# Squares of thirteen norms added up by accumulating transfers ahead of the column sums, and w_down in groups of 3, 3, 4, 4, 4, 4

## What was changed

Of the sixteen norms n1 to n4, eleven (`WHOLE`) have the squares of chunks 0 to 5 written in float32, two chunks to a tile (`sqf`); three accumulating transfers, issued by GpSimd one after the other, add the second tile to the first, the third to the first, and the first to the bfloat16 squares of chunks 6 and 7 (`add`). TensorE then sums 2 chunks instead of 8. Two norms (`HALF`) add chunks 0 to 3 in this way to the squares of chunks 4 and 5, by two transfers, and TensorE sums 4. n2 of tile 3 and n4 of tiles 2 and 3 keep eight sums. The sum and what follows it come later in the list of steps; what does not fit beside the next tile runs on beside the one after (`merged`). The groups of w_down change from 4, 4, 4, 4, 4, 2 to 3, 3, 4, 4, 4, 4, so that the `oc` steps of down0 and down1 have 8 matmuls instead of 6; the load of w_uk moves behind down0, the store of tile 0 behind the third tile of down1 and that of tile 1 into the fourth. The rest of the diff gives buffers their new places.

```diff
-GROUPS = [(g0, min(g0 + GRP, NHC)) for g0 in range(0, NHC, GRP)]
+GROUPS = [(0, 3), (3, 6), (6, 10), (10, 14), (14, 18), (18, 22)]
...
+WHOLE = [(st, tt) for st in ("n1", "n2", "n3") for tt in range(3)] + [("n4", 0), ("n4", 1)]
+HALF = [("n1", 3), ("n3", 3)]
+
+
+def first_sum(nm):
+
+    return 6 if nm in WHOLE else 4 if nm in HALF else 0
+
+
+def merged(a, b):
+
+    return [(a[i] if i < len(a) else []) + (b[i] if i < len(b) else []) for i in range(max(len(a), len(b)))]
+
+
 def closing(nm, n):
 
+    if nm in WHOLE:
+        out = [[] for _ in range(12)]
+        out[0] = [("sq", nm, 6, 2), ("add", nm, 2)]
+        out[5] = [("sqm", nm, 6, 2), ("fin", nm)]
+        for c, i in enumerate((6, 6, 7, 7, 8, 9, 10, 11)):
+            out[i].append(("sc", nm, c))
+        return out
     out = [[] for _ in range(n)]
     out[0] = [("sq", nm, 6, 2), ("sqm", nm, 4, 2)]
     out[1] = [("sqm", nm, 6, 2)]
+    if nm == ("n4", 2):
+        out[4] = [("fin", nm)]
+        for c, i in enumerate((5, 5, 6, 6, 6, 7, 7, 7)):
+            out[i].append(("sc", nm, c))
+        return out
     out[2] = [("fin", nm)]
...
     def opened(nm):
 
-        return [[("sq", nm, 6, 2), ("sqm", nm, 4, 2)], [("sqm", nm, 6, 2)], [("fin", nm)] + scales(nm)[0:2]] + [
-            scales(nm)[i:i + 2] for i in (2, 4, 6)]
+        return [[("sq", nm, 6, 2)], [], [], [("sqm", nm, 4, 2), ("sqm", nm, 6, 2), ("fin", nm)]] + [
+            scales(nm)[i:i + 2] for i in (0, 2, 4, 6)]
 
     def out_tiles(which, tt, nm, beside=()):
+
         for oc in range(8):
             put(("oc", which, oc, tt))
             fill(beside, oc)
-            if oc in (3, 5, 7):
-                put(("sq", nm, oc - 3, 2))
-            if oc in (5, 7):
-                put(("sqm", nm, oc - 5, 2))
+            if nm in WHOLE or nm in HALF:
+                if oc in (2, 4):
+                    put(("sqf", nm, oc // 2 - 1))
+                if oc == 4:
+                    put(("add", nm, 0))
+                if oc == 6 and nm in WHOLE:
+                    put(("sqf", nm, 2), ("add", nm, 1))
+                elif oc == 6:
+                    put(("sq", nm, 4, 2), ("add", nm, 2))
+            else:
+                if oc in (3, 5, 7):
+                    put(("sq", nm, oc - 3, 2))
+                if oc in (5, 7):
+                    put(("sqm", nm, oc - 5, 2))
+        return list(beside[8:])
...
     def proj_stage(which, n):
+        rest = []
         for tt in range(NTT):
-            out_tiles(which, tt, (n, tt), closing((n, tt - 1), 8) if tt else ())
+            rest = out_tiles(which, tt, (n, tt), merged(rest, closing((n, tt - 1), 8) if tt else []))
+        return merged(rest, opened((n, 3)))
...
-            per = len(todo) // ((g1 - g0) * NTT)
+            n_down, n_up = len(todo), (g1 - g0) * NTT
             order = [(j, tt) for j in range(g0, g1) for tt in range(NTT)]
             if gi == 0:
                 order[3:6] = [(1, 0), (1, 1), (0, 3)]
-            for j, tt in order:
-                ds, todo = todo[:per], todo[per:]
+            for i, (j, tt) in enumerate(order):
+                ds = todo[i * n_down // n_up:(i + 1) * n_down // n_up]
...
-    put(("sin",), ("wa", "uk"))
-    out_tiles("down0", 0, ("n2", 0))
-    out_tiles("down0", 1, ("n2", 1), closing(("n2", 0), 8))
-    out_tiles("down0", 2, ("n2", 2), closing(("n2", 1), 8))
-    lat = kvq(0, closing(("n2", 2), 6))
-    out_tiles("down0", 3, ("n2", 3), lat)
-    put(("wa", "uq", 0), ("wa", "qr", 0), ("wa", "uv"), ("wa", "uq", 1), ("wa", "qr", 1))
+    put(("sin",))
+    rest = out_tiles("down0", 0, ("n2", 0))
+    rest = out_tiles("down0", 1, ("n2", 1), merged(rest, closing(("n2", 0), 8)))
+    rest = out_tiles("down0", 2, ("n2", 2), merged(rest, closing(("n2", 1), 8)))
+    beside = merged(rest, closing(("n2", 2), 8))
+    lat = kvq(0, beside[0:6])
+    out_tiles("down0", 3, ("n2", 3), merged(beside[6:], lat))
+    put(("wa", "uq", 0), ("wa", "qr", 0), ("wa", "uk"), ("wa", "uv"), ("wa", "uq", 1), ("wa", "qr", 1))
...
-    proj_stage("w_o", "n3")
-    ffn(1, False, opened(("n3", 3)))
-    for tt in range(3):
-        out_tiles("down1", tt, ("n4", tt), closing(("n4", tt - 1), 8) if tt else ())
-        if tt:
-            put(("store", tt - 1))
-    last, beside = ("n4", 3), closing(("n4", 2), 8)
+    ffn(1, False, proj_stage("w_o", "n3"))
+    rest = out_tiles("down1", 0, ("n4", 0))
+    rest = out_tiles("down1", 1, ("n4", 1), merged(rest, closing(("n4", 0), 8)))
+    rest = out_tiles("down1", 2, ("n4", 2), merged(rest, closing(("n4", 1), 8)))
+    put(("store", 0))
+    last, beside = ("n4", 3), merged(rest, closing(("n4", 2), 8))
...
+        def squares32(nm, i):
+
+            return E.at((8, 12, 4)[i] * K, 1024, F32) if nm[0] in ("n1", "n3") else W3.at(4 * i * K, 1024, F32)
...
-                    if c0 == 0:
+                    if c0 == first_sum(nm):
                         pe.wait_ge(*cb_in.at("cb"))
                         bank_free(product)
                     pe.wait_ge(*act_done.at(("sq",) + st[1:]))
+                    if (nm in WHOLE or nm in HALF) and c0 == first_sum(nm):
+                        pe.wait_ge(*added[2].at(nm))
                     for i in range(n):
                         ins = q.matmul(bank(product), ones, sq_slot(("sq",) + st[1:])[:, i * TT:(i + 1) * TT],
-                                       start=(c0 + i == 0), stop=(c0 + i == N_CHUNKS.get(nm[0], 8) - 1))
+                                       start=(c0 + i == first_sum(nm)), stop=(c0 + i == N_CHUNKS.get(nm[0], 8) - 1))
...
+                elif kind == "sqf":
+                    _, nm, i = st
+                    before = sum_before.get((nm, (2, 0, 1)[i]))
+                    if before is not None:
+                        act.wait_ge(*added[(2, 0, 1)[i]].at(before))
+                    if nm == ("n3", 0):
+                        for tt in range(NTT):
+                            act.wait_ge(*turned[tt].at((NHEAD - 1, tt)))
+                    which = {"n1": "w_out", "n2": "down0", "n3": "w_o", "n4": "down1"}[nm[0]]
+                    for c in (2 * i, 2 * i + 1):
+                        act.wait_ge(*dve_done.at(("read", ("oc", which, c, nm[1]))))
+                    q.activation(out=squares32(nm, i), in_=nsrc(nm, 2 * i, 2), func=AF.Square).then_inc(
+                        *act_done.up(st))
...
+                elif kind == "add":
+                    _, nm, i = st
+                    if i == 0:
+                        pool.wait_ge(*act_done.at(("sqf", nm, 0)))
+                        pool.wait_ge(*act_done.at(("sqf", nm, 1)))
+                        dst, src = squares32(nm, 0), squares32(nm, 1)
+                    elif i == 1:
+                        pool.wait_ge(*act_done.at(("sqf", nm, 2)))
+                        pool.wait_ge(*added[0].at(nm))
+                        dst, src = squares32(nm, 0), squares32(nm, 2)
+                    else:
+                        last = ("sq", nm, first_sum(nm), 2)
+                        pool.wait_ge(*act_done.at(last))
+                        pool.wait_ge(*added[1 if nm in WHOLE else 0].at(nm))
+                        dst, src = sq_slot(last), squares32(nm, 0)
+                    q.dma_start(out=dst, in_=src, accum_op=ALU.add, max_dma_last_dim=4096).then_inc(
+                        *added[i].up(nm, 16))
```

More of the change, by code:

```diff
@@ L19 @@
 NHC = 22
-GRP = 4
 NHEAD = 8
@@ L42 @@
 C_NCOL = 264
-GROUPS = [(g0, min(g0 + GRP, NHC)) for g0 in range(0, NHC, GRP)]
+GROUPS = [(0, 3), (3, 6), (6, 10), (10, 14), (14, 18), (18, 22)]
 LASTG = len(GROUPS) - 1
+GROUP_OF = [gi for gi, (g0, g1) in enumerate(GROUPS) for _ in range(g0, g1)]
 class Signal:
@@ L131, in put @@
             if kind == "sqm":
-                if st[2] == 0:
+                if st[2] == first_sum(st[1]):
                     bk.take("mb" if st[1][0] in ("lq", "lk") else "nb", ("norm", st[1]))
@@ L281, in plan @@
     put(*[("wup", 0, j) for j in range(3)])
-    proj_stage("w_out", "n1")
-    ffn(0, True, opened(("n1", 3)))
+    ffn(0, True, proj_stage("w_out", "n1"))
     def kvq(tt, beside):
@@ L383, in plan @@
             put(("sqm", last, 0, 2))
+        if oc == 4:
+            put(("store", 1))
         if oc == 6:
@@ L469, in build_once @@
         turned = [signal("turned_%d" % i) for i in range(NTT)]
+        added = [signal("squares_added_%d" % i) for i in range(3)]
         out_done = signal("out_done")
@@ L507, in ab @@
         def ab(j, tt):
-            return Bs(((j // GRP) % 2) * 4 + j % GRP, tt)
+            gi = GROUP_OF[j]
+            return Bs((gi % 2) * 4 + j - GROUPS[gi][0], tt)
         def T0(tt):
@@ L519, in build_once, with turned_k @@
         wuvv = wuv.rearrange("p (k n) -> p k n", k=2)
-        RTk = B.at(HSLOT + 10 * K, TT)
+        def turned_k(tt):
+            return B.at(HSLOT + 10 * K, TT) if tt else Dg.at(K, TT)
         def wuq_slot(hd):
@@ L588, in ninv @@
                 return E.at(8 * K, TT, F32)
+            if nm[1] == 0 and nm[0] in N_CHUNKS:
```

(19 more changed lines are left out.)

## The program it belongs to

```python
def rms_norm(x, g):
    xf = x.astype(jnp.float32)
    y = xf * lax.rsqrt(jnp.mean(xf * xf, axis=-1, keepdims=True) + EPS)
    return (y * g.astype(jnp.float32)).astype(x.dtype)
...
def short_conv_mixer(h, w_in, conv_w, w_out):
    b_gate, c_gate, u = jnp.split(h @ w_in, 3, axis=-1)
    return (b_gate * causal_dwconv(c_gate * u, conv_w)) @ w_out

def conv_ffn(h, w_up, conv_w, conv_b, w_down):
    g, v = jnp.split(h @ w_up, 2, axis=-1)
    g = causal_dwconv(g, conv_w) + conv_b
    return (jax.nn.silu(g) * v) @ w_down
...
    for layer in range(DEPTH):                      # DEPTH = 2, D_MODEL = 1024, D_FF = 2816
        hn = rms_norm(h, attn_norm[layer])
        if layer < N_A:
            h = h + short_conv_mixer(hn, sc_w_in[layer], sc_conv_w[layer], sc_w_out[layer])
        else:
            ...
            h = h + mla_attention(hn, w_dq[i], q_latent_norm[i], w_uq[i], w_o[i],
                                  k_nope, k_rope, v, positions)
        h = h + conv_ffn(rms_norm(h, ffn_norm[layer]), ffn_w_up[layer], ffn_conv_w[layer],
                         ffn_conv_b[layer], ffn_w_down[layer])
        if layer == N_A - 1:
            kv = shared_kv(h, kv_in_norm, w_dkv, kv_latent_norm, w_kr, w_uk, w_uv, positions)
    return rms_norm(h, final_norm)
```

## Baseline

| what | us |
|---|---|
| median of 3 timed runs | 1572.21 (1570.74 to 1572.47) |
| span of the profiled execution, slowest core | 1569.6 |
| spans of the eight cores in it | 1566.4 to 1569.6 |
| TensorE busy in that span | 1518.1 (97%) |
| VectorE busy | 1105.7 (70%) |
| ScalarE busy | 566.3 (36%) |
| GpSimd busy | 95.3 (6%) |
| matmul share of the chain of work that ended last | 91% |

### Profiler output for the unedited kernel

How to read it: one execution, slowest core, us unless ns; L and a number is a source line. 1 busy time by engine, 2 the same in 40 slices (tenths; PEclk the granted TensorE clock), 3 DMA queues, 4 the chain that set the end, 5 groups by cost and what they waited for, 6 DMA issues and landing times.

```text
span 1569.6 us, 23546 instructions; the slowest of 8 cores (1566.4 to 1569.6 us)
## 1 busy us (share of the span) xinstructions
PE 1518.1 (97%) x7930; PEld 734.5 (47%) x8088; DVE 1105.7 (70%) x1889; ACT 566.3 (36%) x1019; POOL 95.3 (6%) x135
## 2 busy tenths in 40 slices
PE   5999999999999999999899999999999999999996
PEld 2344444444444444444356666644444444444442
DVE  3887657877778987776666555446877777777776
ACT  3311124322222222255656666744322222222233
POOL 3000000030300000000000000100000000000000
PEclk9999999999999999999999999999999999999998
DMA  9621412331313131202111110431421312131105
GB/s 196 160 41 21 61 41 37 58 75 27 54 27 61 33 50 26 41 0 35 37 19 27 21 23 19 68 55 19 71 33 27 54 22 46 28 54 27 28 1 214
DMA packets 49508, 76.10 MB, mean 48 GB/s; under 512 B 19760, under 2 KB 23600, under 8 KB 48752
## 3 DMA queue, kind: packets, MB, share of 16 engines
q0 software_dynamic: 27936, 53.75, 21.1%
q1 hardware_dynamic: 21456, 20.85, 4.9%
HBM read 107.61 MB, written 8.39 MB: 74 GB/s over the span
## 4 chain that ended last, share of the span: by engine, by line
PE 91%; DVE 4%; DMA 2%; issue 1%; ACT 1%; POOL 1%; DVEq 0%; ACTq 0%; POOLq 0%
PE ps L694 39%; PE ps L709 19%; PE ps L685 7%; PE ps L655 6%; PE ps L780 4%; PE ps L796 4%; PE ps L778 3%; PE ps L724 2%; PE ps L643 2%; PE ps L745 2%; DMA sb_W<-w_in 2%; DVE sb_A L950 1%; PE ps L763 1%; PE ps L753 1%; PE ps L794 0%
## 5 line engine op out<-in xcount | busy, mean ns | idle before, releaser
L694 PE MATMUL ps<-sb_A,sb_W 128*128 128x512 bf16 x2759 | 625.5, 379 | 2.9
L694 PEld LDWEIGHTS ps<-sb_A,sb_W 128*128 128x128 bf16 x2816 | 275.5, 98 | 332.3
L709 PE MATMUL ps<-sb_B,sb_W 128*128 128x512 bf16 x1380 | 327.1, 379 | 1.5
L925 DVE TENSOR_TENSOR sb_h<-ps,sb_h 128x512 f32<-128x512 f32 x384 | 259.7, 688 | 68.1 <-PE ps L685 43.7
L860 ACT ACTIVATE sb_E<-sb_E,sb_cst 128x512 f32<-128x512 f32 x176 | 127.1, 722 | 324.1 <-DVE sb_E L1021 324.0
L709 PEld LDWEIGHTS ps<-sb_B,sb_W 128*128 128x128 bf16 x1408 | 137.8, 98 | 166.1
L853 ACT COPY sb_Dg<-ps 128x512 f32<-128x512 f32 x176 | 103.1, 586 | 271.2 <-PE ps L694 256.2
L1015 DVE TENSOR_SCALAR sb_E<-sb_Dg,sb_cst 128x512 f32<-128x512 f32 x176 | 86.4, 491 | 145.6 <-ACT sb_Dg L853 145.2
L655 PE MATMUL ps<-sb_A,sb_W 128*128 128x512 bf16 x634 | 142.8, 382 | 4.6 <-DVE sb_A L950 2.3
L1021 DVE SCALAR_TENSOR_TENSOR sb_E<-sb_Dg,sb_cst,sb_E 128x512 f32<-128x512 f32 x176 | 132.8, 754 | 18.7 <-DVE sb_E L1018 0.5
L1018 DVE SCALAR_TENSOR_TENSOR sb_E<-sb_Dg,sb_cst,sb_E 128x512 f32<-128x512 f32 x176 | 132.5, 753 | 18.4
(11 more groups left out here) (107 smaller groups left out, 1095.2 us busy)
## 6 DMA issues: line engine op xcount, KB each, us to landing
sb_W<-w_up POOLq DMA_DIRECT2D x44, 512.0 KB, 6.4
sb_W<-w_down POOLq DMA_DIRECT2D x10, 1024.0 KB, 12.0
outT<-sb_h SPq DMA_DIRECT2D x3, 2048.0 KB, 7.4
sb_h<-xT POOLq DMA_DIRECT2D x2, 2048.0 KB, 37.7
sb_W<-w_in POOLq DMA_DIRECT2D x16, 192.0 KB, 19.0
sb_W<-w_in POOLq DMA_DIRECT2D x4, 768.0 KB, 9.0
sb_h<-xT SPq DMA_DIRECT2D x4, 512.0 KB, 11.4
sb_h<-xT POOLq DMA_DIRECT2D x4, 512.0 KB, 24.3
```

What stands on the lines that cost most here:

```text
L694: ins = q.matmul(bank(st), wv[:, k, half, :], As(k, tt), start=(k == 0), stop=(k == 7))
L709: ins = q.matmul(bank(st), dn_slot(gi)[:, j - GROUPS[gi][0], oc * 128:(oc + 1) * 128], ab(j, tt), start=((gi, j) == todo[0]), stop=((gi, j ...
L925: q.tensor_tensor(out=H(oc, tt), in0=bank(product), in1=H(oc, tt), op=ALU.add).then_inc(*dve_done.up(("read", product)))
```

## On the chip

The kernel now needs 1.7% more time.

The kernel became slower: median 1601.85 us of the four timed runs against 1571.87 before, ratio 1.0166 with a 95% interval of 1.0129 to 1.0202.

The account below looks back on a forecast made before the run. The prediction took TensorE to bound the kernel, busy 1518.1 of 1569.6 us. From 1572.2 us it took off 16.0 for the sums saved and added 2 for waits: 1558 us, range 1554 to 1570.

Parts of the forecast that it names:

- What TensorE saves: At the column sums of thirteen norms: 74 matmuls fewer at 0.216 us each, shortening TensorE's chain by 16.0 us.
- The regrouping of w_down is neutral: In w_down: numbers of matmuls and evictions unchanged; its last tiles become 8 matmuls long (1.73 us) instead of 6.
- What an add costs: Ahead of each sum: a 512 KB accumulating transfer, 4.1 us on a straight line from copies, expected 4 to 4.5 us.
- The waits: At the sums: up to three serial adds plus 2.5 us of squares nearly fit a 14 us tile; 2 us in all.
- The way to the other side: At some 8 sums: adds take 6.4 us, TensorE stands 4.1 us or more, 33 us, giving 1589 us; chance of slower 0.15.

## Review

### Why the prediction was wrong

The prediction was 1558 us, faster by 14; the kernel took 1601.9 us in the median and 1590.4 at the least, against 1571.9 before.

- **What TensorE saves: right.** 74 column sums fewer at 0.216 us each, 16.0 us. With the transfers left out and all else of the change kept, the kernel took 1560.8 us against 1574.0, ratio 0.9925 or 11.8 us. The two projection stages (w_out and w_o) gave back exactly 22 matmuls each, 4.75 us of 61.3. About 2 us were lost again to short waits for later scales, which the sum had not counted, and about 2 at the end.
- **The regrouping of w_down is neutral: right.** Alone it took 1572.9 us, ratio 0.9999 (0.9988 to 1.0009).
- **What an add costs: the landing right, its price in a series not.** 4 to 4.5 us were forecast from plain copies of 128 and 256 KB, and the median landing was 4.5 us. But the next add in the series starts 5.1 us after the one before: between a landing and the next issue lie some 0.6 us that the sum had not counted, and what they consist of is not shown.
- **The waits: the step that failed.** "2 us of waits in all" measured 22.5 us at nine sums, and with the longer matmuls at a lower clock about 30. The prediction had itself named the limit: the next tile's first square waits for the last add, so three adds and the squares must fit into a tile's 14 us, 4 us to an add (3.8, worked out in full). It then took 4 to 4.5 as nearly fitting, although 3 x 4.5 + 2.5 = 16 us is already 2 us over at every tile that follows another. The trace has 16.9 us from one norm's first add to the next one's, against 14.3 us of matmuls. No first norm of the four stages waits: in w_out its last add lands 14.1 us after its first is issued, and the sum comes after 14.6. The second norm waits 2.3 to 2.6 us in the first three stages (7.2 in the fourth), and the third pays the excess once more, with waits of 2.3 and 3.0 us, and in w_out with 0.6 us of waiting and 1.7 of slower matmuls. The two norms with half their chunks added wait 1.2 and 0.8 us.
- **Two terms left out.** One norm's last add ran beside the 2 MB store of a finished tile, landed after 8.9 us and kept TensorE for 7.2; with that store held back until the add had landed the wait was 2.4 us and the kernel 1585.0. And behind three of the nine waits of the slowest core TensorE was granted a lower clock: 20 matmuls took 7.1 us instead of 4.3 after the longest, at a granted clock of 0.51.
- **The way to the other side: close in time by luck, wrong in price.** It had 1589 us with 6.4 us to an add and 4.1 us at some 8 sums. The adds were cheaper and the ordinary waits shorter; the store and the clock made up most of the difference. Its chance of 0.15 was too low for a series whose own sum stood over its limit.

The main cause is the length of the series of dependent transfers, 16.9 us to a norm where TensorE's tile has 14.3. With two adds to a norm instead of three, 13.8 us from norm to norm, TensorE waits for no add and the kernel is faster than before: 1567.0 us, ratio 0.9961 (0.9946 to 0.9976), though it saves only 52 matmuls instead of 74. Two other ways out were not tried: a second set of buffers for the squares, which would free a tile's first square from the last add, and a later place of the sums.

### What to carry to other kernels

Work that is moved off the busiest engine onto a series of dependent transfers must be priced by the period of that series, from issue to issue and with the buffer that it has to free, and compared with the period of what it runs beside; one pass that fits says nothing of the second. If the period is over, each further pass pays the excess; shortening the series (two adds and four sums) is what removed the waits here. A wait put into a dense stretch of matmuls can cost more than its length: behind three of nine waits the granted clock fell, with 1.6 to 2.8 us of longer matmuls each, and where the next pass was to wait anyway, the slower matmuls only took the place of that wait.

### What was not expected of the hardware

- An accumulating transfer of 512 KB within the memory landed after 4.5 us, and one of 512 KB of source into 256 KB after 3.9. The straight line through the plain copies of 2.3 us for 128 KB and 2.9 us for 256 KB gives 4.1 for 512. The Trainium skill, "Collectives: The Full Stack", section "The bandwidth ceiling: the fold count and why AG ≠ RS ≠ AR", says of the reduce step of a ReduceScatter that its add needs two source reads. With the fit of the Trainium skill, "DMA: Bandwidth & Descriptors", section "Anatomy of one DMA — SWDGE (gpsimd) path" (2.0 us and the bytes at 436 GB/s), two reads of 512 KB give an estimate of 4.4 us. The landing measured here, 4.5 us, agrees; no run here separates the two reads from the rest of an add.
- From issue to issue in a series such an add took 5.1 us, some 0.6 us more than its landing.
- Beside a store of 2 MB one such add landed after 8.9 us instead of 3.9; with the store held back, the wait for it was 4.8 us shorter.
- After waits of 2.3, 2.5 and 7.2 us in a row of matmuls the granted clock was at its lower level for some us (means of 0.56 and 0.63 over 3.7 us behind the first two, 0.51 over 4 us behind the third) and then 1.00 again; after one of 2.6 us it stayed 1.00. The Trainium skill, "TensorE: Matmul & The Clock Gate", section "HAM oscillation — how this bites in real kernels", describes such a fall behind idle gaps that a wait for a transfer makes. This trace agrees behind three of the nine waits of the slowest core, the 7.17 us wait and the 0.51 behind it among them.
